# New places for the interleaved work of passes 2 and 11 to 16, on one line across all passes

## The chip, the cores and the metric

The kernel runs as one program on the 8 cores of a Trainium2 chip. Each core works on its own share of the sequence and shares no semaphore with the others; the time is that of the slowest core, in device microseconds (us). Before the change the median of three runs is 2696.41 us (2696.0 to 2697.11).

Five engines of a core matter: PE (TensorE, the matmuls, with PEld for its weight loads), ACT (ScalarE, the table functions tanh, exp, ln and gelu, and squares and copies), DVE (VectorE, products, sums and the scan), SP (SyncE, which issues most DMAs) and POOL (GpSimd, which issues casting and gathering DMAs). Each runs its own instructions strictly in order; they meet at semaphores.

## The reference

One layer of a hybrid decoder for 2 sequences of 8192 tokens, model width 1024: a gated feed-forward block, a mixer, a second gated feed-forward block, each with a norm before it and another on its output before the residual add.

```
x = x + 0.5 * norm(swiglu(norm(x), w_gu, w_down))       # FFN1: 1024 -> 2 x 2816 -> 1024
h = norm(x);  p = h @ w_in                              # 1792 columns: x_lru, gate, q, k, v
y1 = rg_lru(x_lru) * gelu(gate)                         # conv of 4 taps, two block-diagonal gates,
                                                        # a = exp(8 r log_sigmoid(lam)),
                                                        # h_t = a h_(t-1) + sqrt(1 - a^2) (i xc)
y2 = window attention(q, k, v)                          # 8 heads, 128 keys back, a sink per head
x = x + norm([norm(y1), norm(y2)] @ w_o)
x = x + 0.5 * norm(swiglu(norm(x), w_gu2, w_down2))     # FFN2
```

The host lays out the tokens in tiles of 512, channels across the 128 partitions.

## The kernel before

**Passes.** A core runs 18 feed-forward tiles (0 to 17), each called a pass; tiles 0 and 1 share one. Passes up to 12 are FFN1; 13 to 15 take FFN1 or FFN2 weights, as the core needs, by a gather on POOL; 16 and 17 are FFN2. A pass is 22 pieces `gu s j` (gate and up, 8 matmuls of 128x512 each, `L568` and `L574`) and 8 pieces `down s m` (22 matmuls, `L598`, in two halves of 11). On PE these follow one another: they are the base of the schedule.

**What is woven in.** Between base pieces stand the pieces of the mixer and the norms of neighbouring tiles:

- `yend`, `yn`, `yr`: the end of the last pass's output. `yend s` is the last of 8 one-matmul sums of squares (`L586`), `yn` makes 1/rms of it on ACT (`L766`, `L769`), `yr s m` scales and adds one of 8 row blocks to x on DVE (`L975`, `L978`).
- `sq`, `fin`, `nr`: a norm: squares on ACT (`L790`), their sum on PE (`L614`), 1/rms on ACT (`L803`, `L806`), products on DVE (`L1015`). Kinds: `mx` (mixer input), `f` (next pass's input), `ln`, `la`, `o`.
- `lp`, `cv`, `xb`, `lg`, `lm`, `ix`, `ls`: the recurrence of tile z, for each of 4 channel blocks c: projection on PE (`L554`), convolution on DVE, a bf16 copy on ACT (`L822`, one buffer `s_xcb`), the two gate matmuls `lg` (`L629`) with tanh, tanh, exp and a square on ACT (`L834` to `L843`), `lm` = sqrt(1 - a^2) as ln and exp on ACT (`L847`, `L849`), product and scan `ls` on DVE (`L1062`, `L1068`). `a_t`, `i_t` and `m_t` have one buffer each: the first tanh of the next `lg` waits for the scan.
- `q`, `k`, `v`, `sc`, `ex`, `nm`, `tr`, `pv`, `yc`, `gp`, `op`, `or`: attention, gelu gate and output projection of a mixer tile, in passes 11, 12, 13, 15, 16 and with `op`, `or` one later. `ex` is the softmax's exp on ACT (`L892`), `tr` a transpose (`L687`) whose copy to `s_pT` ACT makes (`L902`), `pv` the product with the values (`L699`).
- DMA pieces: `xload`, `zst`, `hst`, `hs` on SP; `xcopy`, `hg`, `hl`, `zg` on POOL.

**What sets the order.** A table `PLACES` gives, for each pass and each kind of piece, a number: a piece with number 5.4 stands behind base piece 5 and ahead of base piece 6 of that pass (base pieces 0 to 21 are `gu`, 22 to 29 `down`). `schedule()` sorts the pieces of one pass by that number and joins the passes. Passes 3 to 10 share one row of the table. Every engine walks this one list and takes the pieces it has a part in, so a place in the list sets the order on all engines at once, but no time: an engine runs ahead until a semaphore stops it.

**Limits.** Weights come through a ring of 5 slots in the order of their use (SP issues the loads when the piece that frees the slot comes up in its list). Two pairs of PSUM banks serve `gu`, so gate piece n waits until DVE has taken piece n-2 out of the bank; three banks serve all side pieces, each waiting until ACT has emptied the bank of the third before it. ACT loads a function table when its order goes from one set to another (an ACT_TABLE_LOAD row; ln and tanh are in no common set).

The gelu and the picked weights play no part below. The lines that the steps touch:

Of the kernel before, what the change touches and what calls it, by code (L numbers as in the profile page):

```python
# [1529 lines left out]
```

## Time and profile before

| | |
|---|---|
| median of 3 runs | 2696.41 us |
| the profiled execution | 2697.46 us |
| span of its slowest core (core 3) | 2695.9 us |
| PE busy | 2565.8 us, 95% of the span |
| DVE busy | 1545.5 us, 57% |
| ACT busy | 1464.0 us, 54% |
| POOL busy | 214.7 us, 8% |
| DMA moved | 480.5 MB, mean 178 GB/s |

A row of the timeline reads: start, duration, engine, line, operation, out<-in, shape, number of instructions; in square brackets the engine's idle time before it and what ended that. Rows of the windows view give, for a stretch of time, the length, the busy time of each engine with its number of instructions, the mean granted clock of PE (1.00 is full speed, 2.4 GHz; 0.50 is 1.2 GHz), and the share and rate of the DMA engines. All rows are of core 3.

### The profile page before, as it was taken

The numbers are of one execution on the slowest core, as the hardware profiler recorded it, in microseconds if no ns is written. First come the engines' busy times: TensorE is split into PE (matmuls) and PEld (weight loads), VectorE is DVE, ScalarE is ACT, GpSimd is POOL, SyncE is SP. The second block draws the span as 40 slices with busy tenths as digits, with TensorE's granted clock in tenths as the row PEclk, the third lists the DMA queues.
The fourth block names the chain that finished last, engine by engine and source line by source line (L and its number), as shares of the span: only waits on it lengthen the run. The fifth ranks groups of instructions, "written<-read, shape, count | busy, mean of one in ns | idle before, by whom it ended". The sixth has DMA issues, their size and how long they took to land.

```text
span 2695.9 us, 41737 instructions; the slowest of 8 cores (2682.9 to 2695.9 us)
## 1 busy us (share of the span) xinstructions
PE 2565.8 (95%) x12120; PEld 1152.1 (43%) x12120; DVE 1545.5 (57%) x2468; ACT 1464.0 (54%) x2436; POOL 214.7 (8%) x262
## 2 busy tenths in 40 slices
PE   6999999999999999999999999999899989799797
PEld 2444444444444444444444444444344434344343
DVE  3330876465646565555555765766755666367352
ACT  3122585546363737364646585776764657447421
POOL 1110000000000000000000000001222222000000
PEclk9999999999999999999999999999999999899898
DMA  9976666665867677677878565655556763375344
GB/s 206 169 150 142 148 161 185 171 187 170 206 165 217 165 208 182 194 192 233 207 211 205 180 193 172 201 157 168 163 182 207 219 211 113 103 230 167 103 147 134
DMA packets 178971, 480.50 MB, mean 178 GB/s; under 512 B 27904, under 2 KB 36224, under 8 KB 175808
## 3 DMA queue, kind: packets, MB, share of 16 engines
q1 hardware_dynamic: 136800, 356.67, 42.5%
q0 software_dynamic: 41952, 121.16, 21.3%
q8 instruction: 107, 1.75, 0.3%
q14 instruction: 112, 0.92, 0.1%
HBM read 454.72 MB, written 93.06 MB: 203 GB/s over the span
## 4 chain that ended last, share of the span: by engine, by line
PE 83%; ACT 6%; DVE 5%; issue 3%; DMA 2%; SPq 0%; DVEq 0%; ACTq 0%; POOLq 0%
PE ps L568 24%; PE ps L574 23%; PE ps L598 22%; PE ps L554 9%; PE ps L614 2%; DMA s_ring<-bd 1%; PE ps L586 1%; PE ps L629 1%; DVE s_hnm L1015 1%; DMA s_X<-xs 1%; ACT s_sqn L790 1%; PE ps L677 1%; DVE s_hnf L1015 1%; ACT s_sm L892 1%; DVE s_y L975 1%
## 5 line engine op out<-in xcount | busy, mean ns | idle before, releaser
L568 PE MATMUL ps<-s_hnf,s_ring 128*128 128x512 bf16 x3168 | 766.8, 384 | 23.5 <-DVE s_hnf L1015 11.5
L574 PE MATMUL ps<-s_hnf,s_ring 128*128 128x512 bf16 x3168 | 753.0, 381 | 0.0
L598 PE MATMUL ps<-s_act,s_ring 128*128 128x512 bf16 x2992 | 668.6, 380 | 5.6 <-DMA s_ring<-bd 4.9
L961 DVE SCALAR_TENSOR_TENSOR s_sg<-s_sg,ps 128x512 f32<-128x512 f32 x396 | 271.1, 685 | 461.1 <-ACT s_sg L736 460.7
L736 ACT ACTIVATE s_sg<-ps 128x512 f32<-128x512 f32 x396 | 235.5, 595 | 494.8 <-PE ps L568 486.9
L568 PEld LDWEIGHTS ps<-s_hnf,s_ring 128*128 128x128 bf16 x3168 | 307.9, 98 | 411.2 <-issue 62.7
L574 PEld LDWEIGHTS ps<-s_hnf,s_ring 128*128 128x128 bf16 x3168 | 311.5, 98 | 377.6 <-issue 8.3
L598 PEld LDWEIGHTS ps<-s_act,s_ring 128*128 128x128 bf16 x2992 | 290.6, 98 | 362.2 <-issue 18.3
L967 DVE TENSOR_TENSOR s_act<-ps,s_sg 128x512 bf16<-128x512 f32 x374 | 258.6, 692 | 75.1 <-PE ps L574 49.5
L554 PE MATMUL ps<-s_hnm,s_ring 128*128 128x512 bf16 x832 | 197.8, 385 | 10.3 <-DVE s_hnm L1015 7.3
L790 ACT ACTIVATE s_sqn<-s_X 128x512 bf16<-128x512 f32 x256 | 156.7, 626 | 84.2 <-DVE s_X L978 53.2
L745 ACT ACTIVATE s_y<-ps 128x512 f32<-128x512 f32 x136 | 80.2, 590 | 188.1 <-PE ps L598 188.0
L1015 DVE SCALAR_TENSOR_TENSOR s_hnf<-s_X,s_vec,s_rs_n 128x512 bf16<-128x512 f32 x136 | 93.3, 745 | 143.2 <-ACT s_rs_n L806 142.9
L975 DVE SCALAR_TENSOR_TENSOR s_y<-s_y,s_gh,s_rs_y 128x512 f32<-128x512 f32 x136 | 101.3, 745 | 65.8 <-ACT s_rs_y L769 65.8
L554 PEld LDWEIGHTS ps<-s_hnm,s_ring 128*128 128x128 bf16 x832 | 81.4, 99 | 111.2 <-issue 17.9
L614 PE MATMUL ps<-s_sqn,s_ones 128*128 128x512 bf16 x328 | 88.6, 393 | 42.2 <-ACT s_sqn L790 40.6
L812 ACT ACTIVATE s_xl<-ps 128x512 f32<-128x512 f32 x64 | 38.0, 596 | 156.0 <-DVE s_xl L1022 97.3
L736 ACT ACT_TABLE_LOAD x77 | 98.8, 1283 | 35.5 <-PE ps L568 34.3
L1030 DVE SCALAR_TENSOR_TENSOR s_xc<-s_xl,s_vec,s_xc 128x512 f32<-128x512 f32 x128 | 96.1, 751 | 12.7 <-DVE s_xc L1045 0.5
L978 DVE TENSOR_TENSOR s_X<-s_X,s_y 128x512 f32<-128x512 f32 x128 | 88.6, 692 | 14.7 <-DVE s_y L975 1.8
L1182 POOL DMA_INDIRECT s_ring<-bgu,s_table x66 | 67.9, 1029 | 312.9 <-PE ps L574 148.5
L1068 DVE TENSOR_TENSOR_SCAN s_hseq<-s_a_t,s_hsin,s_i_t 128x512 f32<-128x512 f32 x64 | 82.2, 1285 | 12.2 <-DVE s_i_t L1062 5.5
(163 smaller groups left out, 2204.4 us busy)
## 6 DMA issues: line engine op xcount, KB each, us to landing
s_ring<-bgu SPq DMA_DIRECT2D x286, 512.0 KB
s_ring<-bd SPq DMA_DIRECT2D x208, 352.0 KB
s_ring<-bwin SPq DMA_DIRECT2D x114, 256.0 KB
s_X<-xs SPq DMA_DIRECT2D x96, 256.0 KB, 4.4
z_save<-s_X SPq DMA_DIRECT2D x32, 512.0 KB, 5.1
s_ring<-wgu POOLq DMA_DIRECT2D x22, 512.0 KB
bgu<-s_ring SPq DMA_DIRECT2D x22, 512.0 KB, 8.5
bgu<-wgu POOLq DMA_DIRECT2D x22, 512.0 KB, 8.5
```

What stands on the lines that cost most here:

```text
L554: ins = pe.matmul(bank[:, 0:rhs.shape[2]], lhsT=slot(key)[:, kk * 128:(kk + 1) * 128], rhs=rhs[:, kk, :], start=(kk == 0), stop=(kk == 7))
L568: ins = pe.matmul(bg[:], lhsT=w[:, kk * 256:kk * 256 + 128], rhs=hnf[s % 2][:, kk, :], start=(kk == 0), stop=(kk == 7))
L574: ins = pe.matmul(bu[:], lhsT=w[:, kk * 256 + 128:kk * 256 + 256], rhs=hnf[s % 2][:, kk, :], start=(kk == 0), stop=(kk == 7))
L598: ins = pe.matmul(bank[:], lhsT=w[:, kk % HJ * 128:(kk % HJ + 1) * 128], rhs=act_of(s, kk), start=(kk == 0), stop=(kk == NJ - 1))
L614: ins = pe.matmul(bank[:], lhsT=ones[:], rhs=sqn[kk][:], start=(kk == 0), stop=(kk == n - 1))
L736: ac.activation(out=sg[n % 2][:], in_=ps[2 * (n % 2)][:], func=AF.Tanh, scale=0.5).then_inc(*S["sig"](s, j))
L790: ac.activation(out=sqn[m][:], in_=src, func=AF.Square).then_inc(*S["osq"](kind, t, m))
L961: ve.scalar_tensor_tensor(out=sg[n][:], in0=sg[n][:], scalar=1.0, in1=ps[2 * n][:], op0=ALU.add, op1=ALU.mult).then_inc(*S["gmul"](s, j))
L967: ve.tensor_tensor(out=act_of(s, j), in0=ps[2 * n + 1][:], in1=sg[n][:], op=ALU.mult).then_inc(*S["act"](s, j))
L975: ve.scalar_tensor_tensor(out=ym, in0=ym, scalar=gh[:, g + m:g + m + 1], in1=rs[:], op0=ALU.mult, op1=ALU.mult).then_inc(*S["ya"](s, m))
L1015: ve.scalar_tensor_tensor(out=dst, in0=src, scalar=vec[:, col + kk:col + kk + 1], in1=rs_of(kind)[:], op0=ALU.mult, op1=ALU.mult).then_inc ...
L1030: ve.scalar_tensor_tensor(out=x_c[:], in0=xl[:, c, kk:kk + NT], scalar=cw(c, kk), in1=x_c[:], op0=ALU.mult, op1=ALU.add).then_inc(*S["cv"] ...
```

## The change

Two things change: how the numbers are read, and the numbers of passes 2, 11, 12, 13, 14, 15 and 16. All numbers of the program now lie on one line: pass s begins at 62 + 31 (s - 2), pass 0 at 0, and the whole list is sorted once. A negative number puts a piece ahead of the pass's first base piece, among the `down` pieces of the pass before; a number over 31 puts it into the next pass. The set of pieces is the same (2303), and so is what each one does. In the norm `la` three waits are added that `ln`, ahead of it, has already made.

```diff
@@ PLACES (pass 13; the tables of passes 2, 11, 12 and 14 to 16 likewise)
-        24.9], "lg": [18.4, 21.4, 24.4, 25.61], "lm": [18.45, 21.45, 25.05, 26.85], "ix": [19.3, 22.17, 24.66, 25.43],
...
+        23.38, 25.4], "lg": [18.7, 21.1, 24, 26.31], "lm": [19.45, 22.79, 25.93, 28.58], "ix": [19.9, 23.67, 25.16,
...
@@ def schedule():
+    placed = []
     for s in (0,) + tuple(range(2, NSTEP)):
+        at_pass = 62 + 31 * (s - 2) if s else 0
         base = [("gu", s, j) for j in range(NJ)] + [("down", s, m) for m in range(8)] if s else pair_base()
-        placed = [(n, 0, n, p) for n, p in enumerate(base)]
+        placed += [(at_pass + n, 0, len(placed) + n, p) for n, p in enumerate(base)]
         slots = PLACES[3 if 3 <= s <= 10 else s]
         for name, pieces in pass_pieces(s).items():
-            placed += [(at, 1, len(placed) + n, p) for n, (at, p) in enumerate(zip(slots[name], pieces, strict=True))]
-        out += [p for _, _, _, p in sorted(placed)]
+            placed += [(at_pass + at, 1, len(placed) + n, p) for n, (at, p) in enumerate(zip(slots[name], pieces, strict=True))]
+    out += [p for _, _, _, p in sorted(placed)]
@@ vector, nr()
-                    elif kind == "ln":
+                    else:
                         z = att_pass(t) - 1
```

Three places show what the new numbers do. Line numbers behind the table are 5 higher after the change.

DVE at the head of pass 2, before: the products of the pass's input norm (`s_hnf0`), then the first `gu` (rows of `s_sg0` and `s_act`), then the residual add `yr 0` of tile 0, block by block (`s_y`, `s_X0`).

```order
L1015 SCALAR_TENSOR_TENSOR s_hnf0<-s_ycat,s_vec,s_rs_n 128x512 x8
L961 SCALAR_TENSOR_TENSOR s_sg0<-s_sg0,ps0 128x512
L967 TENSOR_TENSOR s_act<-ps1,s_sg0 128x512
L975 SCALAR_TENSOR_TENSOR s_y<-s_y,s_gh,s_rs_y 128x512
L978 TENSOR_TENSOR s_X0<-s_X0,s_y 128x512
L975 SCALAR_TENSOR_TENSOR s_y<-s_y,s_gh,s_rs_y 128x512
L978 TENSOR_TENSOR s_X0<-s_X0,s_y 128x512
L975 SCALAR_TENSOR_TENSOR s_y<-s_y,s_gh,s_rs_y 128x512
L978 TENSOR_TENSOR s_X0<-s_X0,s_y 128x512
L975 SCALAR_TENSOR_TENSOR s_y<-s_y,s_gh,s_rs_y 128x512
```

And DVE at the same place now.

```order
L1020 SCALAR_TENSOR_TENSOR s_hnf0<-s_ycat,s_vec,s_rs_n 128x512 x8
L980 SCALAR_TENSOR_TENSOR s_y<-s_y,s_gh,s_rs_y 128x512
L983 TENSOR_TENSOR s_X0<-s_X0,s_y 128x512
L980 SCALAR_TENSOR_TENSOR s_y<-s_y,s_gh,s_rs_y 128x512
L983 TENSOR_TENSOR s_X0<-s_X0,s_y 128x512
L980 SCALAR_TENSOR_TENSOR s_y<-s_y,s_gh,s_rs_y 128x512
L983 TENSOR_TENSOR s_X0<-s_X0,s_y 128x512
L966 SCALAR_TENSOR_TENSOR s_sg0<-s_sg0,ps0 128x512
L972 TENSOR_TENSOR s_act<-ps1,s_sg0 128x512
L980 SCALAR_TENSOR_TENSOR s_y<-s_y,s_gh,s_rs_y 128x512
```

Three blocks of `yr 0` stand ahead of the first `gu` of the pass instead of behind it.

ACT in pass 13, before: the last instruction of `lg 12 0` (`s_m_t<-s_a_t`), then `lm 12 0` (two rows), the tanh of `gu 13 19` (`s_sg1`), the copies of `tr 2 5` (`s_pT1`) and of `lp 12 3` (`s_xl`).

```order
L843 ACTIVATE s_m_t<-s_a_t 128x512
L847 ACTIVATE s_m_t<-s_m_t,s_oneb 128x512
L849 ACTIVATE s_m_t<-s_m_t,s_lnhb 128x512
L736 ACTIVATE s_sg1<-ps2 128x512
L902 ACTIVATE s_pT1<-ps4 128x1024
L812 ACTIVATE s_xl<-ps5 128x512
```

ACT at the same place now.

```order
L848 ACTIVATE s_m_t<-s_a_t 128x512
L795 ACTIVATE s_sqn3<-s_ycat 128x512
L741 ACTIVATE s_sg1<-ps2 128x512
L907 ACTIVATE s_pT1<-ps4 128x1024
L817 ACTIVATE s_xl<-ps5 128x512
L917 ACTIVATE s_ycat<-ps6 128x4x128
L852 ACTIVATE s_m_t<-s_m_t,s_oneb 128x512
L854 ACTIVATE s_m_t<-s_m_t,s_lnhb 128x512
```

`lm 12 0` now stands behind the tanh, the two copies and the copy of `pv 2 2` (`s_ycat`); a square of the norm `ln` (`s_sqn3`) has come forward.

PE at the border of passes 14 and 15, before: the second half of the last `down`, the sum of square 6 (`s_sqy0`), `gu 15 0`, and then `yend 14` (`s_sqy1`).

```order
L598 MATMUL ps3<-s_act,s_ring1 128x512 x11
L586 MATMUL ps7<-s_sqy0,s_ones 128x512
L568 MATMUL ps0<-s_hnf1,s_ring2 128x512 x8
L574 MATMUL ps1<-s_hnf1,s_ring2 128x512 x8
L586 MATMUL ps7<-s_sqy1,s_ones 128x512
```

PE at the same border now.

```order
L603 MATMUL ps3<-s_act,s_ring1 128x512 x11
L591 MATMUL ps7<-s_sqy0,s_ones 128x512
L591 MATMUL ps7<-s_sqy1,s_ones 128x512
L573 MATMUL ps0<-s_hnf1,s_ring2 128x512 x8
L579 MATMUL ps1<-s_hnf1,s_ring2 128x512 x8
```

`yend 14` has crossed the border: it stands ahead of the first `gu` of pass 15.

## Rows read from the trace of the kernel before

**Rows 1.** The slowest core in the list of cores: span, mean granted clock.

```profile
core 3: 2695.9 us, clock 0.983
```

**Rows 2.** Windows of passes 2, 11, 12, 13, 15 and 16; columns as in the header.

```profile
core 3: us, PE busy (x) PEld busy (x) DVE busy (x) ACT busy (x) POOL busy (x), PEclk, DMA share, GB/s
269.70:419.10 149.40, 140.76 (x641) 62.63 (x641) 110.84 (x178) 104.40 (x154) 4.73 (x9) 0.99 0.60 155
1450.40:1612.10 161.70, 159.97 (x834) 74.07 (x833) 114.59 (x191) 114.73 (x218) 4.62 (x5) 1.00 0.64 191
1612.10:1796.70 184.60, 177.85 (x905) 81.41 (x904) 127.48 (x210) 129.78 (x240) 5.79 (x5) 0.99 0.56 177
1796.70:1983.50 186.80, 178.11 (x906) 81.53 (x905) 126.43 (x209) 129.09 (x239) 44.03 (x42) 0.99 0.54 168
...
2127.40:2345.20 217.80, 186.04 (x905) 81.97 (x904) 125.21 (x206) 128.38 (x238) 37.14 (x38) 0.94 0.53 166
2345.20:2556.10 210.90, 187.79 (x904) 82.93 (x904) 126.69 (x209) 123.47 (x233) 3.77 (x4) 0.93 0.51 163
```

**Rows 3.** Timeline of pass 2, where PE or DVE waits.

```profile
273.84 0.69 DVE L961 SCALAR_TENSOR_TENSOR s_sg<-s_sg,ps 128x512 f32<-128x512 f32 x1 [17.02 <-ACT s_sg L736]
...
281.90 1.89 PE L568 MATMUL ps<-s_hnf,s_ring 128*128 128x512 bf16 x8 [1.66 <-DVE s_sg L961]
...
335.43 0.38 PE L614 MATMUL ps<-s_sqn,s_ones 128*128 128x512 bf16 x1 [1.15 <-ACT s_sqn L790]
...
338.18 3.31 PE L554 MATMUL ps<-s_hnm,s_ring 128*128 128x512 bf16 x8 [1.92 <-ACT s_rs_n L803]
...
355.36 1.89 PE L554 MATMUL ps<-s_hnm,s_ring 128*128 128x512 bf16 x8 [1.09 <-ACT s_a_t L834]
...
361.70 0.59 PE L629 MATMUL ps<-s_xcb,s_wgb 128*128 128x512 bf16 x2 [1.00 <-ACT s_xcb L822]
```

**Rows 4.** Windows behind two waits of PE; columns as in rows 2.

```profile
1922.75:1925.60 2.85, 2.85 (x13) 1.44 (x14) 2.74 (x7) 2.10 (x5) 0.00 (x0) 0.50 0.01 4
2164.85:2168.10 3.25, 3.25 (x8) 1.17 (x9) 1.03 (x3) 0.00 (x0) 0.00 (x0) 0.51 0.87 338
```

**Rows 5.** Timeline: a wait of PE for weights in pass 5.

```profile
770.56 2.53 PE L598 MATMUL ps<-s_act,s_ring 128*128 128x512 bf16 x11 [1.83 <-DMA s_ring<-bd]
```

**Rows 6.** Timeline of pass 12, its longest wait.

```profile
1747.84 0.71 PE L629 MATMUL ps<-s_xcb,s_wgb 128*128 128x512 bf16 x2 [3.88 <-ACT s_xcb L822]
```

**Rows 7.** Timeline of pass 13, lm 12 0 on ACT and what waits for ACT.

```profile
1916.95 1.28 ACT L847 ACT_TABLE_LOAD   x1
1918.24 0.72 ACT L847 ACTIVATE s_m_t<-s_m_t,s_oneb 128x512 f32<-128x512 f32 x1
...
1922.75 1.03 PE L699 MATMUL ps<-s_pT,s_vtok 128*64 128x512 bf16 x2 [3.48 <-ACT s_pT L902]
...
1930.46 0.38 PE L614 MATMUL ps<-s_sqn,s_ones 128*128 128x512 bf16 x1 [1.09 <-ACT s_sqn L790]
```

**Rows 8.** Timeline of the head of pass 15.

```profile
2131.83 0.38 PE L586 MATMUL ps<-s_sqy,s_ones 128*128 128x512 bf16 x1
...
2135.15 0.75 DVE L975 SCALAR_TENSOR_TENSOR s_y<-s_y,s_gh,s_rs_y 128x512 f32<-128x512 f32 x1 [1.26 <-ACT s_rs_y L769]
...
2141.73 1.46 PE L568 MATMUL ps<-s_hnf,s_ring 128*128 128x512 bf16 x6 [2.62 <-DVE s_sg L961]
...
2164.85 1.44 PE L554 MATMUL ps<-s_hnm,s_ring 128*128 128x512 bf16 x3 [3.42 <-DVE s_hnm L1015]
```

**Rows 9.** Timeline of pass 15: a tanh of ACT that waits for the scan.

```profile
2230.14 0.69 ACT L834 ACTIVATE s_a_t<-ps,s_hb 128x512 f32<-128x512 f32 x1 [1.82 <-DVE s_hseq L1068]
```

**Rows 10.** Waits of PE in pass 15 (total us, times, longest), its first row.

```profile
PE ps L614 <- ACT s_sqn L790: 10.5, 8, 4.2
```

**Rows 11.** Timeline: the first matmuls of pass 16.

```profile
2345.20 3.23 PE L568 MATMUL ps<-s_hnf,s_ring 128*128 128x512 bf16 x5 [2.91 <-DVE s_hnf L1015]
```

**Rows 12.** Groups by line: ACT's table loads at the pieces lm.

```profile
L847 ACT ACT_TABLE_LOAD x62 | 79.5, 1283 | 2.5
```

More of the change, by code:

```diff
@@ L45 @@
     2: {
-        "yr 0": [.01, .11, .18, .98, 1.66, 2.4, 3.14, 3.14], "sq mx 0": [.41, 1.37, 1.48, 2.86, 4.03, 4.54, 5.36,
[7 rows of a table removed]
-        28.54, 30.9], "xload": [15.4, 15.5, 15.5, 18.2, 18.3, 19.22, 20.23, 20.23], "xcopy": [7.7, 16.62, 25.38],
-        "sq f": [15.51, 21.22, 22, 22, 22.53, 22.78, 23.46, 23.99], "fin f": [25.3], "nr f": [27.4, 28.39, 29.23,
-        30.32]},
+        "yr 0": [-1.06, -0.59, -0.17, .84, 2.7, 2.7, 3.17, 3.63], "sq mx 0": [.73, 1.58, 1.64, 1.73, 4.32, 4.44, 5.16,
[7 rows of a table added]
+        [22.25, 23.82, 28.58, 30.91], "xload": [14.73, 15.12, 15.22, 15.22, 17.28, 18.18, 19.91, 21.39], "xcopy":
+        [26.36, 26.38, 26.62], "sq f": [15.31, 20.71, 21.1, 21.31, 21.62, 21.87, 22.54, 23.06], "fin f": [25], "nr f":
+        [29, 29.65, 29.78, 30.11]},
     3: {
@@ L107 @@
-    14: {
-        "yr": [.11, .11, .22, 1.26, 3.38, 3.75, 4.44, 6.56], "zst": [3.57, 4.76, 8.09, 9.61], "sq mx": [2.96, 3.54,
[3 rows of a table removed]
-        23.55, 24.28], "ls": [20.75, 22.42, 23.93, 25.04], "hs": [23.8, 23.8, 24.27, 24.6], "yend": [.61], "yn":
-        [.81], "zg": [13.09], "op": [2.76, 3.57, 3.81, 4.94, 4.96, 5.44, 7.03, 10.51], "fin o": [12.9], "or": [19.36,
-        19.4, 22.33, 22.65, 22.7, 22.8, 23.1, 24.7], "sq f": [22.31, 23.4, 24.4, 24.8, 26.4, 26.7, 27.2, 27.4],
-        "fin f": [28.49], "nr f": [25.99, 28.19, 28.96, 29.19]},
@@ L116 @@
-    15: {
-        "yr": [.11, .22, .82, 1.27, 1.37, 1.37, 2.52, 2.52], "zst": [.01, .81, 1.71, 1.81], "sq mx": [.3, .97, 1.41,
[3 rows of a table removed]
-        13.45, 15.45, 18.75], "hs": [12.2, 13.2, 16.1, 19.2], "yend": [.01], "yn": [.01], "hg": [6.8], "q": [11.4,
[9 rows of a table removed]
-        "yr": [.01, .01, .01, .4, 1, 1, 2, 2], "zst": [.31, 1.95, 3.95, 4.25], "sq mx": [1.19, 1.3, 1.3, 1.3, 2.3,
[3 rows of a table removed]
-        20.15], "hs": [11.6, 17, 19, 21], "yend": [.21], "yn": [.51], "hg": [.01], "q": [10.6, 11.26, 12.46, 12.46],
[8 rows of a table removed]
+        "yr": [-0.79, -0.34, -0.34, -0.34, .4, .4, .4, 1.52], "zst": [2.55, 5.79, 9.58, 11.13], "sq mx": [.83, 1.7,
[3 rows of a table added]
@@ new lines @@
+        23.19, 25.57], "ls": [20.95, 22.73, 24.61, 29.4], "hs": [24.44, 25.17, 32.59, 32.98], "yend": [.01], "yn":
+        [-1.89], "xload": [9.9, 11.53, 12.87, 14.39, 14.57, 17.1, 20.22, 20.54], "q": [.02, .11, .62, 1.52], "k":
[12 rows of a table added]
+        25.25, 27.6], "ls": [20.85, 22.65, 25.65, 28.5], "hs": [25.4, 26.99, 27.23, 29.01], "yend": [.31], "yn":
+        [.51], "q": [1.01, 1.01, 1.2, 1.31], "k": [2.11], "v": [1.01], "hl": [10.9], "sc": [3.9, 5.68, 6.84, 8.85,
[9 rows of a table added]
+        "yr": [.21, .37, .37, .37, .37, .37, .54, .7], "zst": [8.05, 8.85, 11.75, 12.95], "sq mx": [1.29, 1.8, 2.31,
[3 rows of a table added]
+        26.83], "ls": [20.65, 24.8, 26.35, 30.17], "hs": [23.7, 25.39, 28.25, 32.9], "yend": [.01], "yn": [-1.09],
+        "q": [-1.42, .01, .9, 1.3], "k": [1.01], "v": [10.4], "hl": [1.61], "sc": [4.3, 5.62, 7.88, 9.33, 11.68,
[12 rows of a table added]
+        23.65, 27.97], "ls": [20.61, 22.59, 24, 28.18], "hs": [17.64, 20.34, 21.35, 22.23], "yend": [.81], "yn":
[4 rows of a table added]
+        "yr": [-0.89, -0.75, .01, .58, .71, .71, 2.16, 2.16], "zst": [-0.54, -0.49, 10.69, 16.78], "sq mx": [.3, .83,
[13 rows of a table added]
+        "yr": [.11, .21, .41, .9, 1.5, 1.5, 2.3, 2.5], "zst": [2.41, 8.28, 18.6, 21.35], "sq mx": [.4, .45, 1.57,
[3 rows of a table added]
+        "ls": [10.65, 12.35, 16.65, 20.46], "hs": [12.7, 16.19, 20.52, 20.7], "yend": [.02], "yn": [.11], "hg":
[9 rows of a table added]
```

11 lines of the change are left out of this document (removed), and 127 rows, old and new, of the table PLACES.

## The prediction

> **What bounds the kernel now.** I read the list of cores first: the slowest core's span is 2695.9 us at a mean granted clock of 0.983 [rows 1]. The profiled execution took 2697.46 us, so 1.56 us lie outside the span, and it lies 1.05 us above the median of 2696.41; sums below are made against the execution and 1.05 is taken off at the end. Next the busy shares of the engines: PE is busy 2565.8 of 2695.9 us, so at most 130 us of waiting stand to be won, and no PE work is removed here. What can change is where PE waits, and how long it then runs at half clock.
>
> Then the windows by pass. PE is idle 149.40 - 140.76 = 8.6 us in pass 2, 1.7 in pass 11, 6.8 in pass 12, 8.7 in pass 13, 31.8 in pass 15 and 23.1 in pass 16 [rows 2]: 80.7 us in the passes whose numbers change (pass 14 has next to none). DVE and ACT are each busy 57 to 75% in all of them, so neither is full; waits come from order: PE reaches a piece before an engine in the chain ahead of it has worked through what stands earlier in its own list.
>
> Last the timeline, for each wait. A wait costs more than its length: behind the one at 1922.75 the granted clock was 0.50 for 2.85 us, behind the one at 2164.85 it was 0.51 for 3.25 us [rows 4], that is the lower of the two levels, 1.2 GHz, after PE had stood still 3.4 to 3.5 us. Half of such a stretch is lost: 1.4 to 1.6 us each.
>
> Not all can be reached. At the end of pass 15 PE waits 8 times, 10.5 us in all, for the squares of the last norm [rows 10], and 2.91 before the next pass's first matmul [rows 11]; the end of pass 16 has the same chain. PE's and DVE's order there is the same before and after, so I leave those, about 13.4 us in each of the two passes: 80.7 - 26.8 = 54 us are in reach.
>
> **The change, part by part.** The pieces are the same, so nothing is added to an engine but what its order brings. ACT loads a table where its next function is not in the set at hand; counting these along ACT's two lists gives 11 fewer after, 3 each in passes 11, 12 and 15 and 2 in pass 13. At 1283 ns a load [rows 12] that frees 11 x 1.283 = 14.1 us of ACT. ACT does not bound the span, so I count nothing for it by itself; it shortens the waits below. The three waits added to `la` stand behind those of `ln`, which has already made them on the same engine: zero, unless `ln` came later, which the list excludes.
>
> In the row of the load, ACT begins the next function at 1918.24, 0.01 us after the load that began at 1916.95 and took 1.28 [rows 7]. The Trainium skill (ScalarE: Activation LUTs, section "What ACT_TABLE_LOAD costs") gives some 1283 ns for the load and about 1380 ns of drain for each switch, 2.66 us together. The trace agrees with the first and shows no such gap; by the page 11 loads would free an estimated 29 us of ACT instead of 14.1, which would speak for the third rival below.
>
> *Pass 2, head.* DVE stood idle 17.02 us before its first `gu` product at 273.84, then did four blocks of `yr 0` between two `gu`, and PE waited 1.66 us for it at 281.90 [rows 3]. Three blocks now stand ahead of the first `gu`, in that idle time. The wait goes: -1.7. If the blocks start late (they wait for ACT's 1/rms), the first `gu` product is late by up to three blocks of 1.4 us (0.75 and 0.69 [rows 8, 3]), but two gate banks are free there; bounds -1.7 to +2.5.
>
> *Pass 2, later.* A square for `fin mx 1` moves ahead of a `gu` (1.15 at 335.43), `xload 3` and a square of the next norm move earlier (1.09 at 355.36), `lp 1 2` goes ahead of `lg 0 3` on PE, which covers its 1.00 at 361.70 [rows 3]: 3.2 us, and half of one half-clock stretch (the 8 matmuls at 338.18 took 3.31 us, like ones 1.89), since the 1.92 wait ahead of it stays: -4.0. All three copies `xcopy` now sit together on POOL at `down 2 4`; their traffic may delay a weight load. The only price in the trace is the 1.83 us wait of a `down` for its half in pass 5 [rows 5]; between 0 and 1.83 I take +0.6, since DMA is busy 0.60 of pass 2 [rows 2].
>
> *Pass 11.* Small moves at the head; of 1.7 us idle I take -0.5, bounds -1.7 to +2.
>
> *Pass 12.* `lm 11 0` moves on ACT behind `xb 11 1`. PE waited 3.88 us for that bf16 copy at 1747.84 [rows 6], with a half-clock stretch behind it: -3.9 - 1.6. A deferred `lm` is a load of 1.28 and two functions of 0.72 [rows 7], 2.7 us; it now stands ahead of the tanh of the last `gu`, for which `down 12 0` waits. Of 2.7, PE's own work covers about 0.6: +2.1. Together -3.4, bounds -5.5 to 0 (all of it returned).
>
> *Pass 13.* The fence on ACT shows it: PE waited 3.48 us at 1922.75 for the copy `s_pT`, behind `lm 12 0` that began at 1916.95 [rows 7]. `lm 12 0` is now behind that copy: -3.0, the rest being the neighbours' time, and -1.4 of half clock. The square that PE waited for at 1930.46 (1.09) [rows 7] has come forward: -1.1. But the copy `xb 12 1` now stands behind `lm 12 0`, the exps of `ex 2 7`, a copy and `fin ln 2`; in adding these up PE waits about 3 us at `lg 12 1`. Bounds 0 to the 3.88 us of the same kind of wait [rows 6]; I take +3.0, near the upper end since nothing on PE's list covers it. Together -2.5, bounds -5.5 to +1.5.
>
> *Pass 15, head.* `yend 14` ran at 2131.83, behind `gu 15 0`, and DVE's first `yr 14` came at 2135.15, 3.3 us behind it [rows 8]. From there DVE alternates `yr` and `gu`, PE waits 2.62 us at 2141.73, and the recurrence's first projection starts only at 2164.85, after 3.42 us of waiting and at half clock [rows 8, 4]. Now `yend 14` stands ahead of `gu 15 0`, and PE waits there for the last square of `down 14 7`, some 1.2 to 1.4 us by two steps of ACT like the 0.72 of [rows 7]. `yr` then starts near 2131.9 and its first blocks stand ahead of `gu 15 0` on DVE. Walking the two lists with the rows' durations, the projection starts at about 2160.6 and at full clock: 2164.85 - 2160.6 = 4.2, and 1.6 of half clock, less 0.5 for a longer wait at `gu 15 3`: -5.3, bounds -8 (all three waits and the half clock) to +1.2 (only the new wait at the border). What is late next is `gu 15 3`, which waits for its bank behind the early `yr`.
>
> *Pass 15, rest, and pass 16.* Some 12 us of idle are scattered over the middle of pass 15 and 9 over 16; adding up the new order I find no clear winner in the middle: 0 there, -0.7 later in pass 15, -1.5 in pass 16, bounds -6 to +6.
>
> Sum: -1.7 - 4.0 + 0.6 - 0.5 - 3.4 - 2.5 - 5.3 - 0.7 - 1.5 = -19.0 us. I walked only the places that wait now; new waits arise where none was. Nine `lm` are moved back in all, of which I counted two; for the others and all else I allow +3. That gives -16: 2697.46 - 16 - 1.05 = 2680.4 us.
>
> **The rivals.** A difference under 0.2% (5.4 us) can hardly be told from none, so faster means under 2691.0.
>
> First: the gain is given back, within 0.2%. For it: nine `lm` move back, and the scan behind `lm` holds `a_t`; ACT, strictly in order, then stands at the first tanh of the next `lg`, as at 2230.14 for 1.82 us [rows 9]. At seven uncounted places of 1.8 us that is 12.7 us, and 19.0 - 12.7 = 6.3; with one more new wait of 1.8 the gain is 4.5: 2692. Against it: ACT is idle 29 to 42% in these passes [rows 2].
>
> Second, slower: the same chain, but each time long enough that PE stops and drops to the lower clock. A place then costs 1.8 and 1.6 us, 3.4; nine make 31 against 19.0: +12, 2707. It decides from six places on (6 x 3.4 = 20). Against it: one of the nine has to do its harm while PE has no `gu` or `down` to run, and those stand between most side pieces.
>
> Third, more: half of what is in reach goes. 54 us of waits and, behind the longer ones, some ten half-clock stretches of 1.5, 69 together; half is 34: 2662. For it: squares and copies move ahead of table functions in all these passes, and I followed only the larger waits. Against it: pass 15 and 16 hold 28 of the 54, and their middles look evenly matched to me.
>
> **How the numbers follow.** Forecast 0.58, with its own range 2672 to 2690 (the bounds of the head of pass 15 and of the scattered part added in squares, about 9). Given back 0.20, of which a fifth lies below 2691.0; slower 0.10; more 0.12. Faster: 0.58 + 0.12 + 0.04 = 0.74; same 0.16; slower 0.10. For 8 in 10 the range takes in the forecast, most of the returned gain and half of the third: 2664 to 2697.
>
> **What would show it.** Right: no wait of 1.66 at `gu 2 3` and none at the copy `s_pT` of pass 13; `yend` ahead of the first matmul of pass 15 and the projection some 4 us earlier; ACT with 11 fewer loads; the 10.5 us of waits on squares at the end of pass 15 unchanged. Wrong: waits of PE on `s_xcb` longer than 3.88 us would mean that the deferred `lm` decide; new waits on the ring around `down 2 4`, that `xcopy` does; a longer idle at the borders of passes 13 to 16, that the crossing costs more than it saves.

## The result and the profile after

The changed kernel takes 2685.39 us (median of 6 runs) where the kernel before takes 2696.76 (6 runs beside it): the ratio is 0.9945, 95% interval 0.9935 to 0.9956, so 14.8 us less by the ratio and 11.4 by the medians. The forecast was 2680.4 us, 16 us less. Executions in which a whole die ran slower are in no ratio or mean here.

The list of cores of the changed kernel, whose slowest is now core 1.

```profile
core 0: 2669.4 us, clock 0.982
core 1: 2683.4 us, clock 0.982
core 2: 2662.9 us, clock 0.985
core 3: 2678.6 us, clock 0.984
core 4: 2677.8 us, clock 0.983
core 5: 2669.8 us, clock 0.982
core 6: 2677.2 us, clock 0.983
core 7: 2664.7 us, clock 0.984
```

Of cores 0 and 1 one ends 14 us behind the other, and in each other pair (2 and 3, 4 and 5, 6 and 7) one ends 8 to 16 us behind. The kernel before has such a lag too. I call the two the early and the late core of a pair; the time is that of the worst late core. Over 30 executions of the kernel before, the early cores' spans average 2683.7 us, the late ones' 2694.4; over 5 of the changed kernel they average 2665.8 and 2679.0: 17.9 and 15.4 less (standard errors 0.3 to 1.3).

Core 3, on which the forecast was made, went from 2695.9 [rows 1] to 2678.6 us. The windows of its passes 2 and 11 to 16 after the change, to be laid beside rows 2 (columns as there):

```profile
core 3: us, PE busy (x) PEld busy (x) DVE busy (x) ACT busy (x) POOL busy (x), PEclk, DMA share, GB/s
272.20:417.62 145.42, 140.09 (x641) 62.79 (x640) 111.11 (x178) 104.58 (x154) 4.73 (x9) 0.99 0.56 160
1450.41:1609.64 159.23, 159.16 (x833) 74.22 (x832) 112.04 (x188) 110.91 (x215) 4.66 (x5) 1.00 0.68 199
1609.64:1792.00 182.36, 178.59 (x914) 81.98 (x912) 125.11 (x206) 126.95 (x239) 5.86 (x6) 0.99 0.58 177
1792.00:1971.01 179.01, 174.81 (x897) 80.95 (x896) 129.57 (x214) 125.17 (x235) 45.03 (x43) 0.99 0.54 174
1971.01:2117.43 146.42, 144.25 (x667) 64.82 (x665) 84.50 (x131) 82.75 (x126) 41.39 (x40) 1.00 0.60 191
2117.43:2324.10 206.67, 180.53 (x905) 80.92 (x904) 125.55 (x208) 123.75 (x233) 38.68 (x37) 0.96 0.55 178
2324.10:2538.86 214.76, 189.28 (x904) 83.24 (x905) 126.60 (x209) 122.86 (x233) 3.77 (x4) 0.92 0.51 160
```

Passes 12 and 13 go together, since eight matmuls crossed between them (x914 and x897), and so do 14 and 15:

| passes | core 3 before | core 3 after | difference on core 3 | mean difference on six cores | forecast |
|---|---|---|---|---|---|
| 2 | 149.4 | 145.4 | -4.0 | -1.7 | -1.7 - 4.0 + 0.6 = -5.1 |
| 11 | 161.7 | 159.2 | -2.5 | -2.4 | -0.5 |
| 12, 13 | 371.4 | 361.4 | -10.0 | -9.0 | -3.4 - 2.5 = -5.9 |
| 14, 15 | 361.7 | 353.1 | -8.6 | -4.2 | -5.3 - 0.7 = -6.0 |
| 16 | 210.9 | 214.8 | +3.9 | -0.4 | -1.5 |
| these | 1255.1 | 1233.9 | -21.2 | -17.7 | -19.0 |

(143.9 us is the length of pass 14 before, from the same windows view.) The six cores are 1, 2, 3, 4, 5 and 7 of the two profiled executions; a pass is counted there from its first gate matmul to the next pass's. On cores 0 and 6 some 2% of the matmul records are missing, so their passes can't be counted off. The rest of core 3's span, in which no matmul moved, is 3.9 us longer in this execution: 2.5 of it lies ahead of pass 2 and 1.5 in passes 3 to 10. (From the first gate matmul to pass 2 the six cores are 1.4 us longer on average, and DVE's first blocks of `yr 0` moved in there; but a kernel below with the old places there, the one in which only `yend 14` and `yn 14` cross, is as long, so this can't be told from scatter.)

Where PE still waits on core 3, from its timeline:

```profile
371.21 0.59 PE L634 MATMUL ps<-s_xcb,s_wgb 128*128 128x512 bf16 x2 [1.46 <-ACT s_xcb L827]
...
1924.85 0.38 PE L634 MATMUL ps<-s_xcb,s_wgb 128*128 128x512 bf16 x1 [4.01 <-ACT s_xcb L827]
...
2117.07 0.38 PE L591 MATMUL ps<-s_sqy,s_ones 128*128 128x512 bf16 x1 [1.50 <-ACT s_sqy L758]
...
2131.88 0.59 PE L573 MATMUL ps<-s_hnf,s_ring 128*128 128x512 bf16 x2 [3.61 <-DVE s_sg L966]
...
2148.36 1.46 PE L559 MATMUL ps<-s_hnm,s_ring 128*128 128x512 bf16 x6
...
2474.23 0.38 PE L591 MATMUL ps<-s_sqy,s_ones 128*128 128x512 bf16 x1 [3.12 <-ACT s_sqy L758]
```

The first is new in pass 2. The second is the new wait at `lg 12 1`. The third is `yend 14` at the border, the fourth is `gu 15 3`; the fifth row, the first projection of pass 15, has no wait any more (3.42 us in rows 8). The last, in pass 16, is one that the forecast did not have.

### The profile page after: what moved, and what is told of

Read it like the earlier page. It is cut to its first block, busy times and chain, and to the rows that moved or that the text cites. A ratio compares the mean times of both kernels' runs of the same rounds, so it can differ in the third digit from the quotient of the medians.

```text
span 2683.4 us, 41741 instructions; the slowest of 8 cores (2662.9 to 2683.4 us)
## 1 busy us (share of the span) xinstructions
PE 2562.7 (96%) x12120; PEld 1152.6 (43%) x12120; DVE 1544.6 (58%) x2468; ACT 1449.2 (54%) x2425; POOL 216.1 (8%) x262
## 4 chain that ended last, share of the span: by engine, by line
PE 82%; DMA 6%; DVE 5%; issue 3%; ACT 3%; SPq 0%; DVEq 0%; ACTq 0%; POOL 0%; POOLq 0%
PE ps L573 23%; PE ps L579 23%; PE ps L603 22%; PE ps L559 8%; PE ps L619 2%; DMA s_ring<-bd 2%; PE ps L591 1%; DMA s_X<-xs 1%; DMA s_ring<-bwin 1%; PE ps L634 1%; PE ps L692 1%; DVE s_hnf L1020 1%; PE ps L682 1%; DVE s_y L980 0%; DVE s_ycat L1128 0%
## 5 line engine op out<-in xcount | busy, mean ns | idle before, releaser
L619 PE MATMUL ps<-s_sqn,s_ones 128*128 128x512 bf16 x328 | 87.6, 395 | 37.7 <-ACT s_sqn L795 29.4
L1020 DVE SCALAR_TENSOR_TENSOR s_hnm<-s_X,s_vec,s_rs_n 128x512 bf16<-128x512 f32 x120 | 83.5, 745 | 16.9 <-PE ps L559 10.2
```

The costliest lines, as they stand in the source:

```text
L619: ins = pe.matmul(bank[:], lhsT=ones[:], rhs=sqn[kk][:], start=(kk == 0), stop=(kk == n - 1))
L1020: ve.scalar_tensor_tensor(out=dst, in0=src, scalar=vec[:, col + kk:col + kk + 1], in1=rs_of(kind)[:], op0=ALU.mult, op1=ALU.mult).then_inc ...
```

## The experiments

Beside each ratio stand the mean spans of early and late cores; the changed kernel has 2665.8 and 2679.0, the kernel before 2683.7 and 2694.4. The experiments were run in three rounds, with the kernel before beside them in each (2684.5 and 2695.3 beside the first four, 2683.0 and 2693.2 beside the next four, 2683.6 and 2694.8 beside the last two). The changed kernel was not run again in them, and most experiments have 3 to 6 executions, so a difference of 2 us to the changed kernel tells nothing by itself. Where lengths of passes are given for six cores, they are of the profiled execution alone, counted as in the table above.

### The DMA pieces at their old places

```diff
+PLACES[2] |= {"xload": [15.4, 15.5, ...], "xcopy": [7.7, 16.62, 25.38]}
+PLACES[11] |= {"zst": [1.85, ...], "hst": [18.11], "hs": [22.9, 26.77, 26.95, 27.04], ..., "hg": [11.17], ...}
...
+PLACES[16] |= {"zst": [0.31, ...], "hst": [4.5], "hs": [11.6, 17, 19, 21], "hg": [0.01], "hl": [18.44], ...}
```

> The changed kernel with the eight kinds of DMA pieces (xload, xcopy, zst, hst, hs, hl, hg, zg) at their places of before, all others at the new ones. Theory: the forecast's missing 5 us are waits that the new DMA places cause on the cores that are late: in pass 16 the gather hl lands 10 us after its issue instead of 6 and PE waits 2.5 to 3.1 us for it in the end, in pass 12 PE waits 0.8 to 2.4 us for projection weights, in pass 2 0.5 to 1.1 us. Then the slowest core falls by 5 to 7 us: 2679 us, and the cores that are early stay within 1.5 us of 2667. Rival: the places of DMA pieces are without weight, and the slowest core is late by chance: 2685 us, the four late cores as before.

Ratio 1.0007 (0.9994 to 1.002), early 2683.3, late 2694.7. Both expectations fall: the whole gain goes. SP's waits for a scan's result between 1560 and 1620 us on core 3 (line waited for: us in total, times, longest), in the kernel before and then in this one, and the timeline behind the second:

```profile
SPq L1389 <- DVE s_hseq L1068: 10.3, 2, 10.0
```

```profile
SPq L1402 <- DVE s_hseq L1081: 16.3, 1, 16.3
```

```profile
1611.53 0.32 SPq L1404 DMA_DIRECT2D h_save<-s_hseq  x1
1612.00 0.32 SPq L1336 DMA_DIRECT2D s_ring<-bgu  x1
...
1616.85 3.57 PE L581 MATMUL ps<-s_hnf,s_ring 128*128 128x512 bf16 x8 [7.02 <-DMA s_ring<-bgu]
```

The store `hs 10 3` of a scan's result stands at 27.04, its old place, ahead of the scan `ls 10 3` (29.5 before, 29.4 now). SP, in order, stood 16.3 us at that store; the weight load behind it left at 1612.00 and PE waited 7.02 us for it. In the kernel before, the store stands ahead of its scan just the same, and SP stands at it for 10.0 us, yet PE waits for no weights there: the gate weights had gone out ahead of the store, and behind it came the projection weights of `q`, which PE needed later. With the new places PE reaches the border 6 us earlier while the scan ends at the same time, `q` stands further back, and the load behind the store is one of the next `gu`. So the new DMA places are no ballast: how long SP may stand at a store depends on which load is queued behind it and on when PE needs that load. The expectation had looked at the DMA engines and not at SP's order. This wait is not the whole loss: against the changed kernel, passes 12 and 13 take 9.8 us more on the six cores, pass 2 takes 4.2 more (PE waits 2.1 to 4.4 us at an `lg` for the copy `s_xcb`), and passes 14 and 15 take 3.1 more (in pass 15 PE waits 1.6 us or more for picked gate weights). What causes the last two was not followed. Nor does the run tell what the DMA places are worth alone, since it pairs old DMA places with new work.

### Only zst, hs and hl of pass 16 old

```diff
+PLACES[16] |= {"zst": [0.31, 1.95, 3.95, 4.25], "hs": [11.6, 17, 19, 21], "hl": [18.44]}
```

> The changed kernel with only the stores zst and hs and the gather hl of pass 16 at their places of before. Theory: the wait of 2.5 to 3.1 us of PE in pass 16 on the late cores and the half clock behind it go, pass 16 takes 208 to 210 us on all cores instead of 215 on two: 2680 us. Rival (the gather is late because two cores meet, wherever it stands): 2685 us and two to four cores with 215.

Ratio 0.9943 (0.9921 to 0.9966), early 2665.7, late 2678.0: no difference in the time that can be told. In the traces the expected change is there: on the six cores pass 16 takes 208.6 to 211.2 us here, where the changed kernel has 206.9 to 209.4 on four cores and 215.6 and 214.8 on cores 1 and 3. Gather `hl 4` on POOL and the DVE product that waits for it, core 3 of the changed kernel:

```profile
2456.89 0.94 POOL L1264 DMA_INDIRECT s_ycat<-h_save,s_table  x1 [85.44 <-DMA h_save<-s_hseq]
```

```profile
2467.32 0.69 DVE L1081 TENSOR_TENSOR s_ycat<-s_ycat,s_gl 128x512 f32<-128x512 f32 x1 [9.69 <-DMA s_ycat<-h_save,s_table]
```

The same two on core 4 of the changed kernel, also a late core, whose pass 16 is one of the short ones (206.9):

```profile
2457.34 0.95 POOL L1264 DMA_INDIRECT s_ycat<-h_save,s_table  x1 [79.42 <-DMA h_save<-s_hseq]
...
2467.20 0.69 DVE L1081 TENSOR_TENSOR s_ycat<-s_ycat,s_gl 128x512 f32<-128x512 f32 x1 [5.07 <-DMA s_ycat<-h_save,s_table]
```

The same two on core 2 (a late one) of the kernel with the old places:

```profile
2460.41 0.94 POOL L1266 DMA_INDIRECT s_ycat<-h_save,s_table  x1 [85.74 <-DMA h_save<-s_hseq]
```

```profile
2468.43 0.69 DVE L1083 TENSOR_TENSOR s_ycat<-s_ycat,s_gl 128x512 f32<-128x512 f32 x1 [7.98 <-DMA s_ycat<-h_save,s_table]
```

From issue to use it is 10.4 us on core 3 after the change and 8.0 on core 2 here (5.7 to 7.7 on the six cores before, 9.4 to 11.0 after, 5.6 to 8.0 here). But the long landing alone costs PE nothing: core 4 has 9.9 us and its PE does not wait. On core 3 the gather also leaves later, 132.8 us after the pass's first matmul against 126.2 on core 4, since it has to wait until the store of the last scan's result has landed (`h_save<-s_hseq` in its row). Only on cores 1 and 3, where both come together, does DVE reach the product as late as 142 to 143 us (136 to 139 on the other four). Then ACT's exps wait for DVE, and PE waits for a square behind them: 2.48 us on core 1, 3.12 on core 3, 1.42 on core 2 here. So with the new DMA places of pass 16 the gather takes some 3 us longer on every core, and PE pays for it where the gather also starts late; in the time of the whole program this does not show over the scatter. Why it started late on two cores of the six was not tested.

### Nothing crosses a border

```diff
+for s in PLACES:
+    if s:
+        PLACES[s] = {n: [min(max(at, .01), 30.99) for at in v] for n, v in PLACES[s].items()}
```

> The changed kernel with every place held within its own pass (numbers below 0.01 become 0.01, numbers over 30.99 become 30.99), so nothing crosses a border. Theory: the crossing itself is worth what the forecast gave to yend 14 ahead of the first gate matmul of pass 15: passes 14 and 15 together go from 352.8 back to some 358 us, and pass 2 loses 1.7 at its head, pass 11 about 1: 2692 to 2694 us. Rival: the new places inside the passes carry the gain and the crossing gives with one hand what the 1.5 us wait at the border takes: 2684 to 2687 us.

Ratio 0.9959 (0.9948 to 0.9971), early 2670.1, late 2683.7: 4.3 and 4.7 us more than the changed kernel (3.5 and 3.8 when each is set against the kernel before beside it), so the crossing is worth some 4 us, between the two expectations. On core 2 the waits that come back or grow:

```profile
281.18 0.59 PE L577 MATMUL ps<-s_hnf,s_ring 128*128 128x512 bf16 x2 [1.67 <-DVE s_sg L970]
...
1919.61 0.59 PE L638 MATMUL ps<-s_xcb,s_wgb 128*128 128x512 bf16 x1 [5.74 <-ACT s_xcb L831]
...
2128.59 1.01 PE L577 MATMUL ps<-s_hnf,s_ring 128*128 128x512 bf16 x2 [5.63 <-DVE s_sg L970]
```

The wait at `gu 2 3` has its old length again, and the one at `gu 15 3` is 2.0 us longer than with the crossing, while the border's 1.50 is saved. By the windows of core 2, passes 14 and 15 together take 355.5 us here, 352.8 after the change, 358.7 before: of 5.9 us, 2.7 belong to the crossing. On core 7, reckoned likewise, it is only 0.4 (354.9 and 354.5), on cores 4 and 5 the crossing even costs 1 to 2 us. On the mean of the six cores it is 0.5 of the 4.2 us that passes 14 and 15 gained; the crossing gives 1.6 in pass 2 and 2.8 in passes 12 and 13. So the part of the theory that named the place falls: passes 14 and 15 did not go back to some 358 us, and what they gained comes mostly from the places inside them.

### lm 11 0 and lm 12 0 directly behind their lg

```diff
+PLACES[12] |= {"lm": [19.81, 22.35, 25.41, 27.05]}
+PLACES[13] |= {"lm": [18.71, 22.79, 25.93, 28.58]}
```

> The changed kernel with lm 11 0 and lm 12 0 directly behind their lg again, all else new. Theory: these two moves are the gain of passes 12 and 13; the waits of 3.9 us for the bf16 copy in pass 12 and of 3.5 us for the copy s_pT in pass 13 return with a half-clock stretch each, the wait of 4.8 us at lg 12 1 goes: both passes together 366 to 370 us instead of 362.4, in all 2689 to 2692 us. Rival: deferring lm only moves a wait (3.5 us to 4.8 us), the gain of these passes comes from the other new places: 2684 to 2686 us or below.

Ratio 0.9962 (0.9946 to 0.9978), early 2671.0, late 2683.5: 5.2 and 4.5 us lost (4.4 and 3.6 when each is set against the kernel before beside it). The theory holds, in the time at its lower end: on the six cores passes 12 and 13 together take 368.3 us where the changed kernel has 362.2, 4.0 of it in pass 12 and 2.1 in pass 13. On core 4:

```profile
1736.85 0.59 PE L695 MATMUL ps<-s_ident,s_pr 128*128 128x128 bf16 x4 [5.79 <-DVE s_pr L1120]
...
1909.29 0.60 PE L707 MATMUL ps<-s_pT,s_vtok 128*64 128x512 bf16 x1 [3.90 <-ACT s_pT L910]
```

In pass 13 the wait for the copy `s_pT` is back (3.48 in rows 7). In pass 12 PE waits already one piece ahead of the bf16 copy, at a transpose: DVE's `s_pr` stands behind a `gu` product that waited 4.11 us for its tanh, which ACT does after `lm`, four exps and one more table load.

### Only yend 14 and yn 14 cross, all else old

```diff
-        placed = [(n, 0, n, p) for n, p in enumerate(base)]
...
+PLACES[15] |= {"yend": [-1.69], "yn": [-0.89]}
```

> The kernel before with one line for all passes and only two numbers of pass 15 new: yend 14 and yn 14 cross into pass 14 (-1.69, -0.89), as in the changed kernel; everything else old. Theory: the step of the forecast stands on these two: yr starts 3 us earlier, the first projection of pass 15 comes some 2 to 3 us earlier though the border costs PE 2.5 us: 2694 to 2696 us beside 2697.6. Rival: without the early yr on DVE the border's wait is paid and nothing comes back: 2698 to 2700 us.

Ratio 1.0004 (0.9994 to 1.0015), early 2682.7, late 2693.2, within 0.3 us of the kernel before beside it: not to be told from none, and short of the theory's 1.6 to 3.6 us. On core 2 the first projection of pass 15 comes 177.7 us after the start of pass 14, 179.5 before; but the start of pass 16 comes only 1.0 us earlier. On the six cores the projection comes 1.8 us earlier and pass 16 starts 1.4 us earlier, so the crossing by itself moves the head, by a little less than the 2 to 3 us expected, and most of that is kept to the end of the pass; it is too little to show in the time.

### The same for the head of pass 16

```diff
+PLACES[16] |= {"yend": [-0.1], "yn": [-0.08], "yr": [-0.05, -0.05, .3, .58, .71, .71, 2.16, 2.16]}
```

> The changed kernel, and the head of pass 16 given what pass 15 got: the last sum of squares yend, yn and two blocks of yr ahead of the first gate matmul, two more blocks before the first gu product is due. Theory (the crossing lets ACT and DVE work while PE waits at the border anyway): PE's wait of 2.70 us at gu 16 3 and of 2.07 at the projection shrink, the projection comes 2 to 4 us earlier, and here nothing is paid at the border, since PE waits 3.3 us there for the norm as it is: slowest core 2680 to 2683 us instead of 2685. Rival: DVE, busy with the eight products of the norm, only moves the wait, as gu 15 3 now waits 3.6 instead of 2.6 us: no change, 2685 us.

Ratio 0.9935 (0.9914 to 0.9957), early 2660.7, late 2672.7: 5 to 6 us less than the changed kernel by the spans (4 to 5 when each is set against the kernel before beside it; the intervals of the two ratios overlap). The passes settle it: on the six cores pass 16 takes 204.2 us where the changed kernel has 210.8. On core 3 `gu 16 3`, which waits 2.70 us in the kernels before and after:

```profile
2345.76 0.59 PE L575 MATMUL ps<-s_hnf,s_ring 128*128 128x512 bf16 x2 [0.61 <-DVE s_sg L968]
```

The half-clock stretch behind that wait is gone as well (3.4 us at a granted clock of 0.53 after the change, 1.00 here), and the projection comes 33.4 instead of 37.3 us after the pass's first matmul; the wait of 2.07 us at the projection itself stays, against the theory. At the border PE waits 2.8 us for the norm as it is, so `yend` costs nothing there, unlike at pass 15.

### Unread matmuls against the lower clock

```diff
+            def keep_warm(kind, t, n):
+                if kind == "f" and t > 15:
+                    pe.wait_ge(*gate_before(t, 0))
+                    for _ in range(n):
+                        pe.matmul(ps[2 * (gu_turn[t, 0] % 2)][:], lhsT=ones[:], rhs=act[:, 0, :], start=True, stop=True)
...
+                    keep_warm(kind, t, 2 if kk else 10)
                     pe.wait_ge(*S["osq"][kind, t, kk])
...
+                keep_warm(kind, t, 10)
```

> The changed kernel with matmuls added whose results are never read, in the chain that ends passes 15 and 16: 10 before the first, 2 before each further sum of squares of the last norm, 10 behind it, all into the bank that the next gate matmul overwrites. Theory (PE's standing still is what lowers the clock): the granted clock stays near 1.00 there instead of 0.50 for 20 us, of which PE works 7.6 us after the border: up to 3.8 us won at each of two borders, less what the norm's products then hold PE: 3 to 6 us, 2679 to 2682 us. Rival: the clock falls whatever is put there, or the added matmuls delay the sums: 2685 us or above.

Ratio 0.9939 (0.9918 to 0.996), early 2664.9, late 2676.5: 1 to 2.5 us less than the changed kernel, 0.2 to 1.3 when each is set against the kernel before beside it, over 3 executions: less than the 3 expected, and not to be told from none. The same stretch around the border of passes 15 and 16 on core 3, from 12.9 us ahead of the first matmul of pass 16 to 7.5 behind it, after the change and then here (columns as in rows 2); the last row is the part of it behind the border by itself, with 0.9 us more:

```profile
2311.20:2331.60 20.40, 11.06 (x21) 2.58 (x22) 13.10 (x21) 7.14 (x11) 0.00 (x0) 0.50 0.00 0
```

```profile
2302.30:2322.70 20.40, 15.11 (x43) 4.72 (x44) 13.31 (x21) 7.31 (x11) 0.00 (x0) 0.77 0.01 1
...
2316.80:2323.60 6.80, 6.21 (x15) 1.81 (x15) 3.54 (x6) 1.88 (x2) 0.00 (x0) 0.50 0.01 2
```

The mean granted clock of the stretch rises from 0.50 to 0.77, with nothing but the unread matmuls added, so in this stretch it is PE's standing still that lowers it; but it falls again for 6.8 us right behind the border, where PE waits for DVE's products one by one, and PE's matmuls there run at 0.50 as they did without the additions. On the six cores pass 16 is 2.5 us shorter than in the changed kernel and passes 14 and 15 are 1.9 longer, so little arrives.

### The copies xcopy twice

```diff
+                po.dma_start(out=twin[128 * n:128 * (n + 1), cols], in_=xs[13 + n][:, cols]).then_inc(*S["xcp2"](n, m))
```

> The changed kernel with each of the 24 copies xcopy (256 KB) of passes 2 to 9 issued twice, the second to a place that nobody reads. In each pair of cores (0 and 1, 2 and 3, and so on) one core has ended 4 to 17 us after the other in every run so far. Theory: the later one of a pair is late because it gets the smaller share of the pair's DMA traffic and waits for weights: it gets later by 3 to 8 us, the earlier one by under 1.5, and the slowest core is at 2688 to 2693 us. Rival: the traffic has room, the late core is late for another reason: both within 1.5 us of the changed kernel, 2685 us.

Ratio 0.9953 (0.9933 to 0.9973), early 2666.3, late 2680.7 over 3 executions: the late core is 1.7 us later (2.9 when each is set against the kernel before beside it), less than the theory's 3 to 8 but not clear of them. By the windows of passes, on cores 4 and 5 the late core's lag is 12.0 us after pass 5 and does not grow until pass 10 (11.6); in the changed kernel it is 6.8 after pass 5 and 9.7 after pass 10. On cores 2 and 3 it is 8.7 and 9.2, where the changed kernel has 4.5 and 10.4. So in these two pairs more traffic brings the lag earlier, and by pass 10 it is much the same. The traffic is not free: pass 2 takes 149.0 us on the six cores where the changed kernel has 145.6, PE waiting for the `down` weights on all six.

### The best of both, and one lm moved again

The first kernel has the head of pass 16 and the unread matmuls. The second has the head of pass 16 and `lm 12 0` behind `xb 12 1`:

```diff
+PLACES[13] |= {"lm": [20.45, 22.79, 25.93, 28.58]}
```

> The changed kernel with both additions that moved it: the head of pass 16 reordered (it gave 6 us by itself) and the unread matmuls at the ends of passes 15 and 16 (2 to 3 us by themselves). Theory that they add up, since the one removes waits behind the border and the other raises the clock across it: 2676 to 2678 us. Rival (the clock is worth something only while PE, not DVE's products and yr blocks, holds the head up, and with yr ahead of the first gu DVE holds it): 2679 us, as with the head of pass 16 alone.

> The changed kernel with the head of pass 16 reordered, and lm 12 0 of pass 13 moved once more: behind xb 12 1 instead of ahead of it, as lm 11 0 stands in pass 12. Theory (a deferred lm costs what stands right behind it on ACT): PE's wait of 4.8 us at lg 12 1 for the bf16 copy falls to about 2, a wait of 1 to 2 us comes up at the first down of pass 13, passes 12 and 13 together 1 to 3 us shorter than 362.4: 2676 to 2678 us. Rival (the chain lm, ls, next lg through the single buffer a_t decides): lg 12 1's tanh then waits for the scan and holds ACT, the sum stays or grows: 2679 to 2681 us.

The first: ratio 0.9921 (0.9905 to 0.9936), early 2660.2, late 2673.1, as with the head of pass 16 alone. The unread matmuls gave too little by themselves for this run to tell a sum from none, so neither theory nor rival is shown. The second: 0.9914 (0.9895 to 0.9932), early 2658.7, late 2671.8. On core 5:

```profile
1910.97 0.59 PE L637 MATMUL ps<-s_xcb,s_wgb 128*128 128x512 bf16 x2 [0.90 <-ACT s_xcb L830]
...
1918.51 0.59 PE L606 MATMUL ps<-s_act,s_ring 128*128 128x512 bf16 x2 [2.08 <-DVE s_act L975]
```

The wait at `lg 12 1` falls from 5.0 on this core after the change to 0.90 and one of 2.08 us comes up at the first `down`, as the theory had it; passes 12 and 13 take 359.4 us on this core. On the six cores pass 13 takes 177.6 us where the changed kernel has 179.7, so the step itself is worth 2 us in the profiled executions. The early cores gain 2.0 us over the head of pass 16 alone, within the errors. This kernel has the lowest ratio of all that were run and beats the kernel before and the changed kernel (0.9914, upper end 0.9932; the changed kernel has 0.9945, lower end 0.9935); that it beats the head of pass 16 alone is not settled.

## Why the prediction was right, step by step

**The sum.** On the core and in the passes of the forecast -21.2 us were measured, -19.0 were summed; on the six cores it is -17.7. The mechanism holds (matmuls wait less because work stands elsewhere in the lists), but that the sum came out so well is partly luck. On the six cores passes 2, 14 and 15 gave 5.9 us where 11.1 were forecast, passes 11 to 13 gave 11.4 where 6.4 were, and the errors cancel. One reason: the forecast was read off the core that was slowest in that execution. Its pass 2 was 2.6 us and its passes 14 and 15 were 2.5 us longer than the mean of the other five cores, among other things by waits (1.09 and 1.00 at 355.36 and 361.70 in rows 3) that the others had shorter or not at all. The +3 for new waits was an allowance without a named wait: over all executions the early cores gained 17.9, the late ones 15.4, the slowest one about 14.

**Pass 2.** The wait at `gu 2 3` went, and came back as soon as nothing could cross. The waits of 1.15, 1.09 and 1.00 went too on core 3, but a new one of 1.46 came at `lg 1 0` (1.26 to 1.66 on the six cores), and on cores 1, 4, 5 and 7 one of 1.05 to 1.21 at a projection: this step was too large, by 1 on core 3 and by 3.4 on the six cores. `xcopy` costs PE 0.5 and 1.1 us on two of the six cores in pass 2 and nothing on the others; 0.6 was fair.

**Passes 12 and 13.** The two `lm` steps were priced at 4.8 (the other 1.1 of the 5.9 is the square that came forward); undoing them cost 6.1 in the two passes and 3.6 to 5.2 in the spans. So the price of a deferred `lm`, a table load and two functions handed on to the next waiter, was right. The new wait at `lg 12 1` was too small in the sum (3.0): it is 4.01 on core 3 and up to 5.0 on others, and the 3.4 us behind it ran at a granted clock of 0.59 on core 3, which the sum did not have. What the forecast also did not have is the rest of the 10.0 (9.0 on the six cores): 2.8 us on the six cores are the crossing at the border of the two passes, which it had looked through for new waits and not for gains.

**Pass 15.** The projection was to come 4.2 us earlier and at full clock; on core 3 it comes 177.3 instead of 181.4 us after the start of pass 14, on the six cores 1.8 us earlier on average (on core 5 it is later). The border's wait is 1.50 (1.2 to 1.4 were said), that at `gu 15 3` is 3.61, 1.0 longer than the 2.62 before (0.5 was said). By `gu 15 8` 5.5 us are won on core 3 (189.8 to 184.3 from the same start; 5.3 were forecast) and 3.1 on the six cores, by `gu 15 20` 6.0 on core 3, so the middle gave nothing much there, as booked; the stretch behind it gave 2.6, where 0.7 were booked. The crossing of `yend 14`, which the step was built on, is worth 0.5 us (nothing crosses) to 1.4 us (it alone crosses) on the six cores: what the border costs eats most of what the head wins, and the larger part of the 4.2 us comes from the new places inside passes 14 and 15.

**Pass 16.** This step failed on core 3: -1.5 were forecast, +3.9 came. A store and a gather landed late there, which the walk through PE, ACT and DVE could not see; the wait for them (3.12) and a longer time at half clock behind it are what sets core 3 apart from core 2. On core 1 it is +4.2; on the early cores 2, 5 and 7 pass 16 gained 2.5, 3.5 and 1.0, on the late core 4 it gained 3.3, so it is not the late cores as such.

**The rivals.** ACT has 221 table loads where it had 232, 11 fewer as counted, and is busy 1449.2 us instead of 1464.0, 14.8 us less; 11 loads of 1.28 us are 14.1. After each of the 221 loads the next function begins within 0.2 us, so there is no sign of a longer switch, and the third rival got no help from there. That the nine deferred `lm` return the gain (the first two rivals) fell: PE's longest wait on a first tanh is 1.45 us (1.50 before), and the two `lm` that were undone were worth some 5 us. (In the second rival's sum, 31 less 19.0 from 2696.4 gives 2708 us, not 2707.) The ends of passes 15 and 16 were to keep their waits, and did.

**The signs of being wrong.** All three that the forecast named came up, each in a small way. PE's wait on `s_xcb` is 4.01 to 5.0 us, over the 3.88 that was to mean that the deferred `lm` decide; they did not, since undoing two of them costs time. PE waits 0.53 and 1.06 us for weights around `down 2 4` on two cores. And the border of passes 14 and 15 costs 1.50 us that it did not cost before. As thresholds they were set too low to tell the rivals from the forecast.

**The measure.** Against -16 the ratio says -14.8 and the two medians -11.4. The forecast was made on one core; the time is the worst of four late cores, and after the change these scatter more in the profiled execution (2677.2 to 2683.4, against 2693.2 to 2695.9 before).

## What to carry to other kernels

When several in-order engines share one list, a piece moved for one engine changes what is queued on the others, on the DMA-issuing engine above all: a store that stands ahead of the work it waits for cost nothing (10.0 us of SP) while the load behind it was not yet needed, and 7 us of PE (16.3 us of SP) when it was. A wait at a border is the place for work that is due early in the next stage; put it where the engine waits anyway (pass 16, free) rather than where the wait has to be made (pass 15, 1.5 us). A forecast made on one core should ask how the others differ: the slowest core of one execution has waits that are partly its own, and a gain read off it is too large for the rest.
